# Meta rows in four column tiles, the third tile's routing head by head beside the queries, and kept low parts fetched by SyncE

## The chip, the cores and the metric

The kernel runs on one core of one Trainium2 chip. The metric is the time of one execution on the device in microseconds (us), as the median of several runs. One execution was also recorded by the hardware profiler; every duration of a single instruction below comes from that one.

## What the reference computes

512 tokens of width 1024 go through two blocks. The first block has two layers. In each, 16 learned "meta" rows stand ahead of the tokens as rows of the same sequence:

```python
h = concatenate([meta, x], axis=1)                  # 16 + 512 rows of 1024
for l in range(2):
    xn = rmsnorm(h)
    proj = xn @ w_in[l] + b_in[l]                   # c_h, c_b, c_c, c_z, r_q, r_k, r_v, r_z, g_a, g_b
    y_a = short_conv_branch(...)                    # gated convolution, then @ w_conv_out
    y_b = retention_branch(r_q, r_k, r_v, r_z)      # 4 heads: rope, decay, scores, values of 512 columns
    y = (sigmoid(g_a) * y_a + sigmoid(g_b) * y_b) @ w_o[l]
    h = h + rmsnorm(y)
h = h[:, 16:]
```

The second block is a gated linear attention and then PEER, a layer of 16384 one-neuron experts, worked out for tiles of 128 tokens:

```python
q = (xb @ w_q).reshape(128, 8, 2, 128)              # 8 heads, two key sets each
s = einsum('thpd,hpnd->thpn', q, sub_keys)
s_top, i_top = top_k(s, 16)                         # 16 of 128 keys, in each of the 16 sets
cand = s_top[:, :, 0, :, None] + s_top[:, :, 1, None, :]
best, pos = top_k(cand.reshape(128, 8, 256), 16)    # 16 of the 256 pairs
expert = take_along_axis(cand_idx, pos)             # looked up by position
act = gelu(einsum('td,thkd->thk', xb, u[expert]))   # 128 rows of peer_u for each token
out = einsum('thk,thkd->td', softmax(best) * act, v[expert])
```

## The kernel before, in words

**Passes.** The tokens are worked through in two passes of 256. Pass 0 carries the 16 meta rows along (272 columns in all), pass 1 does not. A pass is: first-block layer 0, layer 1 (norm, 48 convolution products, four heads, merge), then the second block's attention and its queries, head by head. The experts of pass 0 (tiles 0 and 1 of 128 tokens) are worked on beside the products of pass 1, and those of pass 1 (tiles 2 and 3) behind its last product.

**Order.** Each engine's program is written out by hand; there is no scheduler. The expert work is a list, `STEPS`, of routing parts, rows, token groups and finishing steps. Up to its index `BESIDE` it is dealt out beside the products at a pace, the rest follows the products. `ISSUES`, made from it by `issue_order`, is the order in which GpSimd issues its gathers: a "row" m is a gather of 128 expert rows of peer_u (into `US` or, behind the products, into `RAW`, the weight buffers that are free by then), whose dot product with the tokens VectorE takes (L1422); a "token group" is four gathers of peer_v for one token of each of four column tiles (into `US`, `VC` or `VD`, L2050) with a sum on TensorE (`tokens_sum`, L639). GpSimd works this list strictly in order, and waits at each entry for its indices and its buffer.

**Products.** A weight matrix comes as halves of 128x1024 values. SyncE loads a half to `RAW`; ScalarE rounds it to the high part `WH` (L971); VectorE makes the low part `WL` (L1387); TensorE multiplies each pair of operands in three fp32r matmuls (high x high, low x high, high x low). `product_T` (L584 to L586) puts the weights' columns on the partitions, `product_rows` (L604 to L606) the tokens. For the last 12 halves, `KEPT`, the low part is stored in pass 0 and fetched back in pass 1 by a DMA that GpSimd issues (L2077).

**A head** of the first block on TensorE (`heads`): four query-key products, the turned output of the head before, the value products (two of 256 columns, each for two tiles of 128 tokens, and in pass 0 for the meta rows again as a third tile of 24 matmuls), `out_rows` of the head before, the scores (L712, L720), four z products, the sums over values. VectorE has in the same order the normed output of the head before (L1663), the rotation (L1701 to L1709), two low parts for the second value product, and the bias of the values (L1727, L1734). The merge multiplies by w_o with four such row products; layer 0 needs the meta rows of it as well. ScalarE squares the result for the norm (L1203, meta rows L1209).

**Routing** of a tile on VectorE: `top_keys` finds the 16 best of 128 in each key set (L1460 to L1472: two sweeps of 8), then over all heads at once the part `cand` casts the indices (L1492) and adds the 256 pairs, `top` searches the pairs of two heads, `eq` looks the keys up in four parts (L1510 and others), `weights` writes the indices `IDX` and starts the softmax. For tile 2 the key searches of its 8 heads go beside the queries of pass 1, and everything else behind them.

## Time and profile before

| | |
|---|---|
| three runs | 3462.86, 3460.02, 3456.37 us |
| median | 3460.02 us |
| the profiled execution | 3461.34 us, of which the profile's span is 3460.0 us |
| mean granted TensorE clock | 0.86 |
| TensorE matmuls (PE) busy | 2596.3 us, 75% |
| VectorE (DVE) busy | 2132.5 us, 62% |
| ScalarE (ACT) busy | 1089.7 us, 31% |
| GpSimd (POOL) busy | 1180.7 us, 34% |

Times of single instructions belong to the profiled execution, whose whole time is 1.3 us above its span. The shares of busy time are means over the whole span, and the stages have different limits: TensorE's share is nearly full while the products run and low behind them, GpSimd's is the other way round. What one stage is worth is therefore read from that stage.

### The profile page before, as it was taken

How to read it: one execution, taken by the hardware profiler on the slowest of the kernel's cores; microseconds unless marked ns; L12 is line 12 of the kernel's file. 1: busy time of each engine (PE TensorE's matmuls, PEld its weight loads, DVE VectorE, ACT ScalarE, POOL GpSimd, SP SyncE). 2: the span in 40 equal slices, each digit the busy share in tenths (PEclk: the TensorE clock that was granted, in tenths of full speed). 3: DMA queues.
4: the chain of work that ended last, by engine and by line, in shares of the span. 5: the costliest groups of instructions: out<-in, count | busy, mean ns of one | idle time of the engine just before them, and what ended most of it. 6: DMA issues, size and time to landing. Idle time of an engine off the chain costs nothing.

```text
span 3460.0 us, 46954 instructions
## 1 busy us (share of the span) xinstructions
PE 2596.3 (75%) x19064; PEld 2186.7 (63%) x19064; DVE 2132.5 (62%) x3904; ACT 1089.7 (31%) x1575; POOL 1180.7 (34%) x1040
## 2 busy tenths in 40 slices
PE   7999989999889867999879999887986100333354
PEld 6999789989878767988779877676674000000010
DVE  5555556545547699998878767663546788444300
ACT  4434445444452333444344434343132000000000
POOL 0000000000000002466435555432604677777575
PEclk9999999999999988999889999998987555555577
DMA  5554345554543546899879999886957889999898
GB/s 170 181 162 156 127 160 157 186 162 148 169 143 119 183 149 225 335 352 332 298 266 402 406 402 372 325 325 234 406 197 259 318 270 381 373 410 409 336 409 352
DMA packets 262518, 931.28 MB, mean 269 GB/s; under 512 B 31968, under 2 KB 33664, under 8 KB 261792
## 3 DMA queue, kind: packets, MB, share of 16 engines
q0 software_dynamic: 149184, 543.23, 40.9%
q1 hardware_dynamic: 113120, 385.07, 32.7%
q8 instruction: 151, 2.47, 0.3%
q14 instruction: 63, 0.52, 0.0%
HBM read 906.02 MB, written 22.15 MB: 268 GB/s over the span
## 4 chain that ended last, share of the span: by engine, by line
PE 53%; DVE 18%; POOL 14%; issue 7%; DMA 4%; ACT 4%; SPq 0%; DVEq 0%; ACTq 0%; POOLq 0%
PE PS L584 11%; PE PS L586 11%; PE PS L585 11%; POOL US L2050 4%; POOL RAW L2039 4%; DVE WL L1387 3%; PE PS L604 3%; PE PS L741 3%; PE PS L605 3%; PE PS L606 3%; PE PS L639 3%; POOL US L2039 3%; DMA US<-in_peer_v,IDXT 2%; POOL VC L2050 2%; DVE US L1422 2%
## 5 line engine op out<-in xcount | busy, mean ns | idle before, releaser
L2039 POOL DMA_INDIRECT US<-in_peer_u,IDX x360 | 484.8, 1347 | 1766.2 <-DVE GW L1530 1312.0
L584 PE MATMUL PS<-XH,WH 128*128 128x256 f32 (+1 forms) x3136 | 908.6, 290 | 63.8 <-DVE WL L1387 41.8
L585 PE MATMUL PS<-XL,WH 128*128 128x256 f32 (+1 forms) x3136 | 898.5, 287 | 0.0
L586 PE MATMUL PS<-XH,WL 128*128 128x256 f32 (+1 forms) x3136 | 898.5, 287 | 0.0
L1387 DVE TENSOR_TENSOR WL<-RAW,WH 128x1024 fp32r<-128x1024 f32 x604 | 726.3, 1218 | 128.4 <-ACT WH L971 127.0
L971 ACT ACTIVATE WH<-RAW 128x1024 fp32r<-128x1024 f32 x616 | 641.0, 1051 | 425.9 <-PE PS L606 216.7
L584 PEld LDWEIGHTS PS<-XH,WH 128*128 128x128 f32 x3136 | 602.5, 192 | 105.7 <-issue 54.1
L586 PEld LDWEIGHTS PS<-XH,WL 128*128 128x128 f32 x3136 | 603.1, 192 | 0.0
L585 PEld LDWEIGHTS PS<-XL,WH 128*128 128x128 f32 x3136 | 601.8, 192 | 0.0
L2050 POOL DMA_INDIRECT US<-in_peer_v,IDXT x368 | 382.0, 1038 | 293.2 <-PE PS L639 120.0
L639 PE MATMUL PS<-US,BED 128*32 128x512 f32 x1472 | 227.8, 748 | 202.3 <-DMA US<-in_peer_v,IDXT 202.2
L1422 DVE CUSTOM_DVE_ANT_0 US<-US,HNA 128x1024 f32<-128x1024 f32 x256 | 307.5, 1217 | 21.2 <-DMA US<-in_peer_u,IDX 20.7
L639 PEld LDWEIGHTS PS<-US,BED 128*32 128x32 f32 x1472 | 46.0, 125 | 342.7 <-issue 209.0
L604 PE MATMUL PS<-WH,XH 128*128 128x256 f32 x768 | 224.6, 292 | 39.6 <-DVE WL L1387 39.6
L1422 DVE CUSTOM_DVE_ANT_0 RAW<-RAW,HNB 128x1024 f32<-128x1024 f32 x152 | 184.5, 1224 | 111.6 <-DMA RAW<-in_peer_u,IDX 107.8
L606 PE MATMUL PS<-WH,XL 128*128 128x256 f32 x768 | 221.2, 288 | 0.0
L605 PE MATMUL PS<-WL,XH 128*128 128x256 f32 x768 | 221.1, 288 | 0.0
L2039 POOL DMA_INDIRECT RAW<-in_peer_u,IDX x152 | 167.4, 1101 | 59.7 <-issue 43.9
L1422 DVE CUSTOM_DVE_ANT_0 US<-US,HNB 128x1024 f32<-128x1024 f32 x104 | 126.4, 1224 | 96.8 <-DMA US<-in_peer_u,IDX 94.3
L604 PEld LDWEIGHTS PS<-WH,XH 128*128 128x128 f32 x768 | 150.7, 196 | 48.3 <-issue 47.8
L626 PE MATMUL PS<-I,AC 128*128 128x128 f32 x4 | 1.5, 373 | 225.5 <-DVE GW L1430 225.5
L584 PE MATMUL PS<-RH,WH 128*128 128x256 f32 (+1 forms) x512 | 149.5, 292 | 14.5 <-DVE RL L1676 14.5
(287 smaller groups left out, 4206.4 us busy)
## 6 DMA issues: line engine op xcount, KB each, us to landing
RAW<-in_halves SPq DMA_DIRECT2D x616, 512.0 KB, 4.5
low<-WL SPq DMA_DIRECT2D x12, 512.0 KB, 6.1
WL<-low POOLq DMA_DIRECT2D x12, 512.0 KB, 4.8
US<-in_peer_v,IDXT POOLq DMA_INDIRECT x368, 8.8
US<-in_peer_u,IDX POOLq DMA_INDIRECT x360, 8.1
rows<-HW SPq DMA_DIRECT2D x10, 512.0 KB, 3.8
HW<-in_x SPq DMA_DIRECT2D x8, 512.0 KB, 5.5
DT<-in_decay SPq DMA_DIRECT2D x16, 256.0 KB, 4.9
```

The lines of the kernel that those rows point to most:

```text
L584: mm(PS[:, i, 0:hi - lo], wh[:, k, cols], xh[:, k, lo:hi], start=k == 0, stop=False)
L585: mm(PS[:, i, 0:hi - lo], wh[:, k, cols], xl[:, k, lo:hi], start=False, stop=False)
L586: t = mm(PS[:, i, 0:hi - lo], wl[:, k, cols], xh[:, k, lo:hi], start=False, stop=k == nk - 1)
L604: mm(o, xh[:, k, a:a + 128], wh[:, :, k, :], start=k == 0, stop=False)
L605: mm(o, xh[:, k, a:a + 128], wl[:, :, k, :], start=False, stop=False)
L606: t = mm(o, xl[:, k, a:a + 128], wh[:, :, k, :], start=False, stop=k == 7)
L639: t = mm(ACC[gb % 2][32 * c:32 * c + 32, 512 * h:512 * h + 512], weight_at(v, c), SETS[q][:, c, 512 * h:512 * h + 512], start=i == 0, stop ...
L971: do(WH[:, j % NSPLIT, :], RAW[:, j % NRAW, :], ACT.Copy).then_inc(*sig("hi_done").by(j))
L1387: e.tensor_tensor(WL[:, j % NSPLIT, :], RAW[:, j % NRAW, :], f32(WH[:, j % NSPLIT, :]), ALU.subtract).then_inc(*sig("lo_done").by(j))
L1422: e.tensor_tensor_reduce(row_at(m), row_at(m), normed[gb // 2][:, gb % 2, :], 1.0, 0.0, ALU.mult, ALU.add, AC[:, gb % 2, n:n + 1]).then_in ...
L2039: go(out=row_at(m), out_offset=None, in_=d["peer_u_2"], in_offset=bass.IndirectOffsetOnAxis(ap=IDX[:, gb % 2, n:n + 1], axis=0)).then_inc( ...
L2050: go(out=SETS[q][:, c, :], out_offset=None, in_=d["peer_v_2"], in_offset=bass.IndirectOffsetOnAxis(ap=IDXT[:, gb % 2, t:t + 1], axis=0)).t ...
```

## The change

**Meta rows.** In pass 0 the 24 matmuls for the meta rows of a value product (16 products: 4 heads, 2 layers, 2 column halves) and of w_o in layer 0 (4 products) become `product_meta`: 8 fp32 matmuls straight from `RAW`, with the meta rows' fp32 columns (`XM`, `YM`, copied by ScalarE, the columns beyond 16 set to zero) as stationary operands of 32 columns in four column tiles; each tile sums two of the eight parts of the inner dimension. ScalarE copies the four partial sums (`VS`, `WS`), and `fold` adds the four tiles with one more matmul against a matrix of ones and zeros. It stands in front of the full product now, not behind; the fold of the values stands behind the scores, and the bias behind it. SyncE reuses a half of `RAW` only when `product_meta` has read it.

**Routing.** For tile 2 the work behind the key searches is done head by head beside the queries (`early`): the pairs of a head, the search of the pairs of the head before together with the key search, with heads 4 and 5 the look-up for heads 0 to 3, and then the indices of rows 256 to 319. Behind the queries stay the last head's search, the look-up for heads 4 to 7 and the weights. The list is rewritten to go with it: rows 256 and on stand between the parts of the routing, and their issue may come ten steps ahead.

**Low parts.** SyncE issues the fetch of the kept low parts, under another name of the same memory (`WLB`).

```diff
     n = BESIDE_TOKENS
+    m = 256
     for k, part in enumerate(route_parts(2)):
         steps += [part, tokens[n]] + ([finish[0]] if k == 1 else []) + ([close[0]] if k == 3 else [])
+        if k % 2 == 0:
+            steps += rows[m:m + 2]
+            m += 2
         n += 1
     for k, part in enumerate(route_parts(3)):
-        steps += [part] + rows[256 + 2 * k:258 + 2 * k] + tokens[n:n + 1 if n < 64 else n]
-        n = min(n + 1, 64)
-    m = 256 + 2 * len(route_parts(3))
+        steps += [part] + rows[m:m + 2]
+        if k % 2 == 0 and n < 64:
+            steps.append(tokens[n])
+            n += 1
+        m += 2
...
+def indexed_at(m):
+
+    if m // 128 == 2:
+        return BESIDE if m % 128 < HALF_TILE else STEPS.index(("route", 2, ("eq", 3), ROUTE_COST))
+    return ROUTED[m // 128]
...
-            made, ahead = ROUTED[n // 128], 11 if n < 136 else 4
+            made, ahead = indexed_at(n), 11 if n < 136 else 10 if 256 <= n < 256 + HALF_TILE else 4
...
+            def product_meta(done, out, key, x):
+
+                j = half[0]
+                i = bank(out, *key)
+                for n in range(2):
+                    pe.wait_ge(*dma(f"raw_in{(j + n) % NRAW}").at(j + n))
+                w = RAW[:, j % NRAW:j % NRAW + 2, :].rearrange("p h (k n) -> p h k n", k=8)
+                for n in range(2):
+                    for c in range(4):
+                        t = mm(PS[32 * c:32 * c + 32, i, 0:256], x[:, 2 * c + n, :], w[:, :, 2 * c + n, :],
+                               start=n == 0, stop=n == 1)
+                t.then_inc(*done.by(*key))
+                raw_used[j] = raw_used[j + 1] = (done, key)
+                experts(beats.more(1.0))
+
+            def fold(done, out, key, parts):
+
+                i = bank(out, *key)
+                pe.wait_ge(*sig("fold_set").at())
+                mm(PS[0:NM, i, 0:parts.shape[-1]], FOLD[:, :], parts, start=True, stop=True).then_inc(*done.by(*key))
...
                         for n in range(2):
-                            product_rows(sig("mm_v"), sig("vv_done"), (p, h, n), XH, XL, [xo, xo + 128], g == 1)
                             if g == 0:
-                                product_rows(sig("mm_vm"), sig("vm_done"), (p, h, n), XH, XL, [0])
+                                pe.wait_ge(*sig("fold_set").at())
+                                pe.wait_ge(*sig("xm_done").at(p, 1))
+                                product_meta(sig("mm_vm"), sig("vs_done"), (p, h, n), XM)
+                            product_rows(sig("mm_v"), sig("vv_done"), (p, h, n), XH, XL, [xo, xo + 128])
                     if h > 0:
                         out_rows(p, h - 1)
                     if h == 4:
                         break
                     scores(p, h)
+                    if g == 0:
+                        pe.wait_ge(*sig("vs_done").at(p, h, 1))
+                        fold(sig("mm_vf"), sig("vm_done"), (p, h), VS[:, :, :].rearrange("p a b -> p (a b)"))
...
+                if p == 0:
+                    pe.wait_ge(*sig("ym_done").at(p, 7))
                 for n in range(4):
-                    product_rows(sig("mm_wo"), sig("y2_done"), (p, n), YH, YL, [xo, xo + 128], p != 0)
+                    if p == 0:
+                        product_meta(sig("mm_wom"), sig("ws_done"), (p, n), YM)
+                    product_rows(sig("mm_wo"), sig("y2_done"), (p, n), YH, YL, [xo, xo + 128])
                     if n == 2:
                         beats.pace = PACE["none"]
-                    if p == 0:
-                        product_rows(sig("mm_wom"), sig("y2m_done"), (p, n), YH, YL, [0])
+                    for m in ([n - 1] if n else []) + ([3] if n == 3 else []) if p == 0 else []:
+                        pe.wait_ge(*sig("ws_done").at(p, m))
+                        fold(sig("mm_wof"), sig("y2m_done"), (p, m), WS[:, m % 2, :])
...
+                            if g == 0:
+                                act.wait_ge(*sig("mm_vm").at(p, h, n))
+                                if h > 0:
+                                    act.wait_ge(*sig("mm_vf").at(p, h - 1))
+                                do(VS[:, n, :], PS[:, banks.of(sig("vs_done"), p, h, n), 0:256], ACT.Copy).then_inc(
+                                    *sig("vs_done").by(p, h, n))
...
+            def early(h):
+
+                src, vals, idx = top_of[0][0:3]
+                dve.wait_ge(*sig("sc_done").at(1, h, 0))
+                after_own()
+                top16([(src[:, n, :], vals[:, n, :], idx[:, n, :]) for n in (2 * h, 2 * h + 1)]
+                      + ([top_of_head(2, h - 1)] if h > 0 else []))
+                candidates(2, h, h + 1)
+                if h == 4:
+                    lookup(2, 0, 0, 4)
+                    lookup(2, 1, 0, 4)
+                elif h == 5:
+                    lookup(2, 2, 0, 4)
+                    lookup(2, 3, 0, 4)
+                    indices(2, 0, 4)
...
-                pool.wait_ge(*sig("indexed").at(gb))
+                pool.wait_ge(*sig("indexed").at(gb, 4 if gb == 2 and n < HALF_TILE else 8))
...
+            def low_parts_back(upto):
+
+                while back[0] < min(upto, 2 * HALVES):
+                    j = back[0]
+                    back[0] += 1
+                    if j - HALVES in KEPT:
+                        done, key = freed_by.get(j - NSPLIT, (None, None))
+                        if done is not None:
+                            sp.wait_ge(*done.at(*key))
+                        q = (j - HALVES) % NSPLIT
+                        sp.wait_ge(*dma(f"low_kept{q}").at(max(i for i in KEPT if i % NSPLIT == q)))
+                        go(WLB[:, j % NSPLIT, :], d["low"][KEPT.index(j - HALVES)]).then_inc(
+                            *dma(f"low_in{j % NSPLIT}").by(j))
```

The first place is TensorE in head 0 of layer 0, at the border from the query-key products (272 columns) to the value products; `PS` is PSUM, `WH` and `WL` the parts of the weights, `XH` and `XL` those of the normed input. Before:

```order
L585 MATMUL PS<-XL,WH 128x272
L586 MATMUL PS<-XH,WL 128x272
L604 MATMUL PS<-WH,XH 128x256
L605 MATMUL PS<-WL,XH 128x256
L606 MATMUL PS<-WH,XL 128x256
```

And in the changed kernel:

```order
L611 MATMUL PS<-XL,WH 128x272
L612 MATMUL PS<-XH,WL 128x272
L650 MATMUL PS<-RAW,XM 32x256 x8
L630 MATMUL PS<-WH,XH 128x256
L631 MATMUL PS<-WL,XH 128x256
L632 MATMUL PS<-WH,XL 128x256
```

Eight matmuls from `RAW` stand ahead of the first full product. Behind the scores of the same head (L760, L768), where the z products follow, there is one instruction more than before, the fold:

```order
L760 MATMUL PS<-QK 128x256 x2
L760 MATMUL PS<-QK 128x128 x2
L768 MATMUL PS<-QK 16x272 x2
L660 MATMUL PS<-VS,FOLD 16x512
L610 MATMUL PS<-XH,WH 128x272
```

In this place the fold waits for ScalarE's second copy, and the first z product stands behind it.

The second place is GpSimd around the last query product of pass 1; `IDXT` are the indices of token groups, `IDX` those of rows, and x4 is one token group or four rows. Before:

```order
L2050 DMA US<-in_peer_v,IDXT 128x1024 x88
L2077 DMA WL<-low 128x1024 x12
L2050 DMA VD<-in_peer_v,IDXT 128x1024 x4
L2050 DMA US<-in_peer_v,IDXT 128x1024 x8
L2050 DMA VD<-in_peer_v,IDXT 128x1024 x4
L2050 DMA US<-in_peer_v,IDXT 128x1024 x4
L2050 DMA VC<-in_peer_v,IDXT 128x1024 x4
L2050 DMA US<-in_peer_v,IDXT 128x1024 x4
L2050 DMA VC<-in_peer_v,IDXT 128x1024 x4
L2050 DMA VD<-in_peer_v,IDXT 128x1024 x4
L2050 DMA US<-in_peer_v,IDXT 128x1024 x4
L2039 DMA US<-in_peer_u,IDX 128x1024 x4
```

And in the changed kernel:

```order
L2184 DMA US<-in_peer_v,IDXT 128x1024 x88
L2173 DMA US<-in_peer_u,IDX 128x1024 x4
L2184 DMA VD<-in_peer_v,IDXT 128x1024 x4
L2184 DMA US<-in_peer_v,IDXT 128x1024 x4
L2173 DMA RAW<-in_peer_u,IDX 128x1024
L2184 DMA US<-in_peer_v,IDXT 128x1024 x4
L2173 DMA RAW<-in_peer_u,IDX 128x1024 x3
L2184 DMA VC<-in_peer_v,IDXT 128x1024 x4
L2184 DMA VD<-in_peer_v,IDXT 128x1024 x4
L2173 DMA RAW<-in_peer_u,IDX 128x1024 x2
L2173 DMA US<-in_peer_u,IDX 128x1024 x2
```

Rows 256 to 259 (the first x4 of `in_peer_u`) stood behind ten token groups, and stand now ahead of the first of them; the following rows and token groups alternate. The 12 low parts are gone from this queue.

The third place is VectorE beside one head of the queries in pass 1; `SC` are the scores, `TV` and `TI` the best keys and their positions, `BV_146` and `BP` those of the pairs. Before, a key set's search is five rows for each head:

```order
L1460 MAX TV<-SC 128x8 x2
L1463 MAX_INDEX TI<-TV,SC 128x8 x2
L1466 MATCH_REPLACE SC<-TV,SC 128x128 x2
L1469 MAX TV<-SC 128x8 x2
L1472 MAX_INDEX TI<-TV,SC 128x8 x2
```

And in the changed kernel, for one head:

```order
L1536 MAX TV<-SC 128x8 x2
L1536 MAX BV_146<-SC 128x8
L1539 MAX_INDEX TI<-TV,SC 128x8 x2
L1539 MAX_INDEX BP<-BV_146,SC 128x8
L1542 MATCH_REPLACE SC<-TV,SC 128x128 x2
L1542 MATCH_REPLACE SC<-BV_146,SC 128x256
L1545 MAX TV<-SC 128x8 x2
L1545 MAX BV_146<-SC 128x8
L1548 MAX_INDEX TI<-TV,SC 128x8 x2
L1548 MAX_INDEX BP<-BV_146,SC 128x8
L1569 CAST TF<-TI 128x32
L1570 TENSOR_TENSOR SC<-TV 128x256
```

The single rows between the pairs are the search among the pairs of the head before; the last two are the cast and the sums of this head.

## Rows read from the trace of the kernel before

**Rows 1.** Busy time by stretch (stretch, length, engines, clock, DMA share, GB/s), pass 0.

```profile
30.00:985.00 955.00, 905.80 (x6924) 862.64 (x6925) 524.39 (x800) 427.64 (x593) 0.00 (x0) 0.97 0.51 162
```

**Rows 2.** The same view, three stretches of the value products, head 1, layer 0.

```profile
240.90:246.70 5.80, 5.80 (x50) 5.80 (x50) 4.62 (x11) 2.06 (x2) 0.00 (x0) 1.00 0.02 6
246.70:249.50 2.80, 2.80 (x25) 2.75 (x24) 2.70 (x5) 0.00 (x0) 0.00 (x0) 1.00 0.00 0
249.50:251.50 2.00, 0.15 (x2) 0.00 (x0) 2.00 (x3) 1.75 (x2) 0.00 (x0) 1.00 0.61 164
```

**Rows 3.** TensorE's waits, 177 to 418 us (total, times, longest), value products.

```profile
PE PS L604 <- DVE WL L1387: 5.6, 3, 1.9
```

**Rows 4.** Timeline of VectorE (start, duration, operation, wait before it), head 1.

```profile
240.27 1.66 DVE L1663 SCALAR_TENSOR_TENSOR Z<-PS,GNG,Z 128x256 f32<-128x256 f32 x4 [3.13 <-PE PS L683]
...
249.07 2.35 DVE L1387 TENSOR_TENSOR WL<-RAW,WH 128x1024 fp32r<-128x1024 f32 x2
```

**Rows 5.** Timeline of TensorE and VectorE, head 0 of layer 0.

```profile
189.72 0.28 PE L604 MATMUL PS<-WH,XH 128*128 128x256 f32 x1
...
190.44 0.73 DVE L1701 TENSOR_TENSOR RP<-QK,CS 128x544 f32<-128x544 f32 x1 [3.88 <-ACT QK L1136]
...
194.63 2.35 DVE L1387 TENSOR_TENSOR WL<-RAW,WH 128x1024 fp32r<-128x1024 f32 x2
```

**Rows 6.** Timeline of TensorE, a pair of token sums between products.

```profile
2434.78 1.92 PE L639 MATMUL PS<-US,BED 128*32 128x512 f32 x16
```

**Rows 7.** Busy time by stretch, ahead of the merge of layer 1.

```profile
948.20:950.90 2.70, 0.00 (x0) 0.00 (x0) 2.18 (x5) 1.70 (x3) 0.00 (x0) 0.92 0.61 170
950.90:954.30 3.40, 3.31 (x17) 3.34 (x18) 1.98 (x2) 1.61 (x3) 0.00 (x0) 0.56 0.65 242
```

**Rows 8.** Timeline of ScalarE, end of the merge of layer 0.

```profile
508.73 0.39 ACT L1203 ACTIVATE JY<-PS 128x256 f32<-128x256 f32 x1 [3.32 <-PE PS L606]
...
511.58 0.37 ACT L1209 ACTIVATE JY<-PS 16x256 f32<-16x256 f32 x1 [1.87 <-PE PS L606]
```

**Rows 9.** Timeline of VectorE, queries of pass 1 and behind them.

```profile
2615.49 0.49 DVE L1460 MAX8 TV<-SC 128x8 f32<-128x128 f32 x2 [3.59 <-ACT SC L1349]
...
2622.06 0.49 DVE L1460 MAX8 TV<-SC 128x8 f32<-128x128 f32 x2 [3.59 <-ACT SC L1349]
...
2634.71 0.29 DVE L1492 CAST TF<-TI 128x256 f32<-128x256 uint32 x1
...
2637.24 0.75 DVE L1460 MAX8 BV<-SC 128x8 f32<-128x256 f32 x2
...
2641.58 0.75 DVE L1460 MAX8 BV<-SC 128x8 f32<-128x256 f32 x2
...
2659.45 2.29 DVE L1510 TENSOR_TENSOR SC<-BF,IO 128x2048 f32<-128x2048 f32 x1
...
2697.47 1.23 DVE L1422 CUSTOM_DVE_ANT_0 US<-US,HNB 128x1024 f32<-128x1024 f32 x1 [16.23 <-DMA US<-in_peer_u,IDX]
...
2930.23 1.23 DVE L1422 CUSTOM_DVE_ANT_0 RAW<-RAW,HNB 128x1024 f32<-128x1024 f32 x1
```

**Rows 10.** Timeline of GpSimd, the same stretch.

```profile
2627.56 1.01 POOL L2050 DMA_INDIRECT VD<-in_peer_v,IDXT  x1 [12.59 <-PE PS L586]
...
2660.91 1.65 POOL L2050 DMA_INDIRECT VC<-in_peer_v,IDXT  x1 [6.75 <-DMA out<-VC]
...
2690.76 0.93 POOL L2039 DMA_INDIRECT US<-in_peer_u,IDX  x1 [0.30 <-issue]
```

**Rows 11.** Busy time by stretch, behind the products.

```profile
2690.70:2798.40 107.70, 12.44 (x64) 2.29 (x64) 94.12 (x264) 0.31 (x1) 65.14 (x52) 0.55 0.77 274
2816.00:2930.00 114.00, 0.00 (x0) 0.00 (x0) 97.19 (x157) 0.00 (x0) 89.32 (x81) 0.50 0.98 367
2960.00:3250.00 290.00, 101.57 (x448) 17.28 (x448) 138.18 (x224) 1.38 (x6) 220.85 (x227) 0.52 1.03 410
```

**Rows 12.** DMA issues (count, KB each, us to landing), kept low parts.

```profile
WL<-low POOLq DMA_DIRECT2D x12, 512.0 KB, 4.8
```

More of the change, by code:

```diff
@@ L32 @@
 STRIP = 32
+HALF_TILE = 64
 def route_parts(gb):
+    if gb == 2:
+        return [("route", gb, part, ROUTE_COST) for part in (("last", 0), ("eq", 0), ("eq", 1), ("eq", 2), ("eq", 3),
+                                                             ("weights", 0))]
     parts = [(("late", g), ROUTE_COST) for g in range(8)] if gb == 3 else []
@@ L159, in issue_order @@
         out.append((max(s - ahead, made + 1, free + 1), kind, n))
-    return sorted(out, key=lambda issue: issue[0])
+    return sorted(out, key=lambda issue: issue[:2])
 ISSUES = issue_order()
@@ L368, in two_blocks @@
         US = put("US", [128, SLOTS, 1024])
+        first = top[0] - 4096
+        XM, YM = (at(name, [128, 8, 32], F32, first + 1024 * n) for n, name in enumerate(("XM", "YM")))
+        VS = at("VS", [128, 2, 256], F32, first + 2048)
+        WS = at("WS", [128, 2, 256], F32, first - 4096)
+        FOLD = at("FOLD", [128, NM], F32, first - 2048)
         IDX = put("IDX", [128, 2, 128], U32)
@@ L591, in product_T, with product_rows @@
                 experts(beats.more(nk / 8))
-            def product_rows(done, out, key, xh, xl, starts, last=True):
+            def product_rows(done, out, key, xh, xl, starts):
                 j = half[0]
@@ L609, in product_rows @@
                     experts(beats.more(1.0))
-                if last:
-                    freed_by[j] = freed_by[j + 1] = (done, key)
-                    half[0] += 2
+                freed_by[j] = freed_by[j + 1] = (done, key)
+                half[0] += 2
+            def product_meta(done, out, key, x):
[15 more added lines that the diff above has]
+                mm(PS[0:NM, i, 0:parts.shape[-1]], FOLD[:, :], parts, start=True, stop=True).then_inc(*done.by(*key))
             def experts(span):
@@ L1497, in route @@
                 elif part == "top":
                     after_own()
-                    top16([(cand[:, k + q, :], bv8[:, k + q, :], bp[:, k + q, :]) for q in range(2)])
-                elif part == "eq" and k % 2 == 0:
-                    flat_bp = bp[:, :, :].rearrange("p h k -> p (h k)")
-                    if k == 0:
-                        after_own()
-                        e.tensor_scalar(BI[:, 0, :], flat_bp, 4, None, ALU.logical_shift_right).then_inc(*step.by())
-                        e.tensor_scalar(BI[:, 1, :], flat_bp, 15, None, ALU.bitwise_and).then_inc(*step.by())
-                        after_own()
-                        e.tensor_copy(BF[:, :, :], BI[:, :, :]).then_inc(*step.by())
+                    top16([top_of_head(gb, k), top_of_head(gb, k + 1)])
+                elif part == "last":
@@ L1517, in route @@
-                    after_own()
-                    e.tensor_reduce(EF[:, k // 2, :], eq2, AX.X, ALU.add).then_inc(*step.by())
+                    first = 4 if gb == 2 else 0
+                    lookup(gb, k, first, 8)
+                    if k == 3:
+                        indices(gb, first, 8)
                 else:
+                    bv8 = top_of[gb % 2][4]
                     gw = GW[:, gb % 2, :].rearrange("p (h k) -> p h k", h=8)
-                    after_own()
                     if gb > 1:
@@ L2052, in tokens_in @@
                            *dma(f"v_in{q}").by(v, c))
-            follow, half, issued, back = Follow(beats), [0], [0], [0]
+            follow, half, issued = Follow(beats), [0], [0]
             def issues(upto):
@@ L2064, in issues @@
                         tokens_in(n)
-            def low_parts(upto):
-                while back[0] < upto:
-                    j = back[0]
-                    back[0] += 1
-                    if j - HALVES in KEPT:
-                        done, key = freed_by.get(j - NSPLIT, (None, None))
-                        if done is not None:
-                            pool.wait_ge(*done.at(*key))
-                        q = (j - HALVES) % NSPLIT
-                        pool.wait_ge(*dma(f"low_kept{q}").at(max(i for i in KEPT if i % NSPLIT == q)))
-                        pool.e.dma_start(WL[:, j % NSPLIT, :], d["low"][KEPT.index(j - HALVES)].bitcast(R32)).then_inc(
-                            *dma(f"low_in{j % NSPLIT}").by(j))
             def beat(n=1):
@@ L2148, in sync_program @@
             go = sp.e.dma_start
-            follow, loaded, half, kept = Follow(beats), [0], [0], [0]
+            follow, loaded, half, kept, back = Follow(beats), [0], [0], [0], [0]
             def loads(upto):
@@ L2172, in take @@
                 low_parts(half[0] + 1)
+                low_parts_back(half[0] + 3)
             def beat():
```

156 lines of the change are left out of this document (107 added, 49 removed).

## The prediction

> **What bounds the kernel now.** I began with busy time by stretch and asked of each stretch which engine is never idle. From 30 to 985 us, the first pass of the two first-block layers, TensorE is busy 905.80 of 955 us at 0.97 of its clock, VectorE 524.39, and GpSimd not at all [rows 1]: this stretch costs what TensorE's instructions cost, plus TensorE's few waits. After the last query product (about 2627 us) it is the other way round: TensorE is nearly idle and the gathers of GpSimd and the VectorE work that feeds on them set the pace [rows 9 to 11]. The change puts its first part into the first stretch and its second around the border to the last, so each is summed from its own stretch.
>
> **Meta rows: what is removed.** Of the four row products of the values in each head, the two for the 16 meta rows are 24 matmuls each. In head 1 of layer 0 the full product takes 5.8 us (x50 in the window), the meta product 2.8 [rows 2], or 0.117 a matmul. There are 2 of them in 4 heads of 2 layers, and 4 in the merge of layer 0: 20 x 2.8 = 56 us of TensorE.
>
> **What is added.** Each becomes 8 fp32 matmuls of 256 columns in four column tiles. The nearest row is the token sums: 16 matmuls of 512 columns in the same four tiles, between fp32r products, take 1.92 us [rows 6]; a half of that in columns and a half in count gives 0.48, and 0.12 for changing over: 0.6 us. Four of those stand side by side, so that one matmul of 512 columns alone is 1.92 / 4 = 0.48, one of 256 columns 0.24; if the four tiles did not overlap here, 8 x 0.24 would be 1.9 us. I take 0.6, since the row is of the same tiles. The fold over the four tiles is one matmul of 512 columns in the heads, 0.5 us, and of 256 in the merge, 0.3 with the change over. So the naive gain is 56 - 20 x 0.6 - 8 x 0.5 - 4 x 0.3 = 38.8 us.
>
> **What waits next.** That is not what I expect, because of the second value product. In heads 1 to 3 it already waits: between 249.5 and 251.5 TensorE works 0.15 of 2.0 us [rows 2], and in all three heads of layer 0 the wait ends with the low part made by VectorE (5.6 us in 3 waits) [rows 3]. VectorE's chain there is fixed by the end of the query-key products: it starts on the normed output at 240.27, goes on to the rotation, and only then makes two low parts, 249.07 plus 2.35 [rows 4]. None of that waits for the meta product, so removing the first of the two (246.7 to 249.5) only makes this wait longer: from 1.9 to about 3.6 us, the new meta products of 0.6 lying one before and one inside. Then the clock: an idle stretch of 2.7 us ahead of the merge of layer 1 is followed by 3.4 us at a granted clock of 0.56, in which 17 matmuls run [rows 7], where at 0.117 each 28 would; that is some 1.4 us lost. A wait of 3.6 us will meet this in most heads; I take 1.2 us each (bounds 0 and 1.9). So a head of 1 to 3 gains the second meta product alone: 2.8 - 0.5 (fold) - 1.2 = 1.1 us, 6 heads, 7 us. In head 0 there is no normed output to turn; the rotation starts at 190.44 and two low parts end at 196.98 [rows 5], and TensorE would arrive at 196.7 (a full product of 5.8 and a meta product of 0.6 on each side of it, the first at about 189.7): a wait of 0.3. 5.6 - 1.2 - 0.3 - 0.5 = 3.6, two heads, 7 us. What hides the copy of the partial sums on ScalarE and the bias on VectorE is the work of out_rows and the z products between them; a wait there would cost about a square's 0.4 [rows 8] and an addition of like size a head, 0.8.
>
> In the merge, 4 x 2.8 - 4 x 0.6 - 2 x 0.3 = 8.2 us go, but the end becomes longer. Now the squares of the last full product (508.73) are done while its meta product runs, and one square of the meta rows (511.58, 0.37) is left [rows 8]. Afterwards two squares, a copy, a fold and two more squares follow the last full product one behind the other: five operations at 0.37 to 0.39, the two folds of 0.3 and the turns between the engines, 3.2 us in place of 0.6. 8.2 - 2.6 leaves 5.6. Two extra copies of meta columns delay each norm by 0.2 us or so: 0.5 off. Part one: 7 + 7 + 5.6 - 0.5 = 19. Of the small waits that I have put at nothing each can only take from it, so I take 18 us; bounds 6 (the clock costs 1.9 in every head, and the tiles do not overlap) and 36 (no wait for the low parts).
>
> **Routing of the third tile.** The searches of one key set stand 6.57 us apart (2615.49, 2622.06) and wait 3.59 of that: a pair costs 2.98 us [rows 9]. Two candidate heads cost 4.34 us (2637.24 to 2641.58), so one more head beside a search is 2.17, its eighth of the candidate sums some 0.5: 5.65 us a head, still under the pace. With heads 4 and 5 come the look-ups for four heads, half-sized operations of 2.29 / 2 us, six of them, and small ones: 8.3 us. From head 4's start at 2615.49 the first 64 rows' indices are thus ready at 2615.5 + 2 x 5.65 + 8.3 = 2635.1, and VectorE leaves the queries at 2646.4 instead of 2634.7, 11.7 us later. What it no longer has to do then: the candidates 2.5 (2634.71 to 2637.24), 3.5 of 4 pairs 15.2, half of six look-ups 6.9, small ones 0.4: 25.0 us. Net 13.3. And the wait of 16.23 us before the first dot product at 2697.47 goes [rows 9]: row 256 is issued at 2690.76, behind the gathers of ten token groups from 2627.56 on [rows 10]; now rows 256 to 259 stand right behind the indices, and 6.7 us from issue to dot product [rows 9, 10] brings them in at 2642, before VectorE comes for them. 29.5 us by VectorE.
>
> **Can the gathers follow?** Up to row 385, the last before tile 2's weights, 130 rows and 12 groups of 4 tokens are left: 178 gathers. They start at 2635.1 instead of 2627.56 [rows 10], since token group 52 now stands behind row 259. At 290 / 227 = 1.28 us each [rows 11] the last is issued at 2863, at 114 / 81 = 1.41 us [rows 11], the rate while VectorE multiplies almost without pause, at 2886. A wait for the buffer of tile 0's output (6.75 now [rows 10]) may be 10. With 7.9 us from issue to the end of the dot product [rows 9, 10] that is 2871 to 2904, against VectorE's 2931.5 [rows 9] - 29.5 = 2902. Both limits meet; the gain is 27.5 to 29.5. I take 28, bounds 12 (further waits in the queue, where every gather behind a blocked token group is late) and 36. The GPSIMD Engine Reference of the Trainium skill (Specifications) says that GpSimd's way to SBUF is shared with VectorE and that VectorE instructions with two SBUF inputs contend with it. The dot product has two, and the two rates here agree with that; by this rule alone the 1.41 would hold throughout and the gain be 27.5.
>
> **Low parts by SyncE.** Nothing: GpSimd's next gather after them starts at 2627.56 behind TensorE, not behind them [rows 10]. They land 4.8 us after issue [rows 12], and three query products of 24 matmuls lie between, some 8 us; if SyncE issued them so late that this cover were gone, each of the 12 would cost up to those 4.8, but SyncE has few loads left to wait for there.
>
> **The sum.** The profiled execution took 3461.3 us (span 3460.0); the median of the three runs is 3460.0, 1.3 lower. 3461.3 - 18 - 28 = 3415.3; as a median **3414 us**.
>
> **Rivals.** *Gathers bound the end.* If the queue is the limit from 2635 on, its later start of 7.5 us is a loss and the second part is worth 0 to 12: 3460 - 18 - 6 = 3436. For it: GpSimd's rate of 1.41; against it: between 2690.7 and 2798.4 it issued 52 gathers in 107.7 us [rows 11], 1.28 x 52 = 67 us of work, so over a third of its time was free. 15 in 100.
> *The meta products pay in full.* Should the second value product not wait for VectorE, heads 1 to 3 gain 4.0 each instead of 1.1: 36 + 28 gives 3396. Against it: [rows 3, 4]. 11 in 100.
> *Slower: VectorE falls behind in the queries.* Row 256 now stands ahead of token groups 52 and on in GpSimd's queue, so each us by which the head-by-head work exceeds its sum stops all gathers for one. 28 us late the second part is worth nothing, 46 us late all is; that needs 8 us more in each of heads 0 to 5, that is 13.6 instead of 5.65. At 60 us late: 3474. Against it: [rows 9], where the same operations are timed. 4 in 100.
> *No change to be measured*, both parts lost in waits: 4 in 100.
>
> **How the numbers follow.** The forecast holds 66 in 100: its own range is 18 (6 to 26) and 28 (16 to 36), 3400 to 3438. With most of the gather rival and of the full payment the range is 3393 to 3442. Faster by over 0.2% (7 us, about what a measurement of this kernel tells from none): 0.66 + 0.15 + 0.11 = 0.92; within it 0.04; slower 0.04.
>
> **What would show it.** In head 1 of layer 0: a meta product of 0.6 us; a wait of 3 to 4 us before the second value product, ended by the low part, and a granted clock near 0.5 behind it in most heads; the queries' start 15 to 20 us earlier. Indices for rows 256 on 8 us after the last query product, the first dot product within 25 us of it, where it is 70 now; row 385's dot product 28 us nearer to it; gathers at 1.3 to 1.4 us without gaps between. It is wrong if the meta product takes 2 us, if the wait ahead of the second value product doesn't grow, or if GpSimd's gaps stay.

## The result, and the profile after

The changed kernel takes 3415.23 us (median of 4 runs, 3403.84 to 3417.88) against 3459.81 us of the kernel before: a ratio of 0.9865, 95% interval 0.9841 to 0.9889. The forecast was 3414 us. The profiled execution took 3415.24 us, span 3413.9 us. One kernel's executions lie further apart than the three runs of before suggest: over all sets of runs that kernel ranged from 3445 to 3480 us, and its median moved between 3453 and 3460.

Where the 46.0 us between the two spans come from is read from the start of each stage's first matmul in the timeline of TensorE (the last two lines: the end of row 385's dot product, and the span). The lead is by how much the changed kernel is earlier at that point:

| stage | before | after | lead |
|---|---|---|---|
| first head, layer 0 | 177.62 | 175.86 | 1.8 |
| merge, layer 0 | 448.38 | 442.44 | 5.9 |
| layer 1 | 525.77 | 515.83 | 9.9 |
| merge, layer 1 | 925.28 | 909.40 | 15.9 |
| second block, pass 0 | 987.71 | 970.57 | 17.1 |
| queries, pass 1 | 2574.41 | 2554.48 | 19.9 |
| row 385 done | 2931.5 | 2887.5 | 43.9 |
| end | 3460.0 | 3413.9 | 46.0 |

Some 20 us stand ahead of the last product and 26 behind it. The stretches of the value products in head 1 of layer 0, in the view of busy time by stretch (columns as in [rows 1]), after:

```profile
237.50:243.50 6.00, 6.00 (x53) 5.72 (x48) 4.75 (x11) 2.33 (x3) 0.00 (x0) 1.00 0.56 175
243.50:247.30 3.80, 1.08 (x17) 0.42 (x16) 3.77 (x5) 2.27 (x3) 0.00 (x0) 1.00 0.29 87
247.30:250.70 3.40, 3.34 (x17) 3.38 (x18) 2.78 (x3) 0.00 (x0) 0.00 (x0) 0.57 0.95 316
```

The second row lies between the two full products: TensorE's meta product is its 1.08 us, and the rest is a wait. In the third row the granted clock is 0.57 and 17 matmuls run in 3.4 us, as in [rows 7]. TensorE's waits in the heads of layer 0 (total, times, longest), and that wait in the timeline, answer [rows 3]:

```profile
PE PS L630 <- DVE WL L1463: 8.2, 3, 2.8
```

```profile
247.36 0.36 PE L630 MATMUL PS<-WH,XH 128*128 128x256 f32 x1 [2.78 <-DVE WL L1463]
```

The three waits are longer than before (8.2 us, were 5.6), and VectorE's chain in the same head is that of [rows 4], shifted by 4.2 us with all that precedes it:

```profile
236.06 1.66 DVE L1787 SCALAR_TENSOR_TENSOR Z<-PS,GNG,Z 128x256 f32<-128x256 f32 x4 [3.13 <-PE PS L731]
...
244.86 2.35 DVE L1463 TENSOR_TENSOR WL<-RAW,WH 128x1024 fp32r<-128x1024 f32 x2
```

What the new operations cost, in the timeline of TensorE in head 0 (ahead of the first full product, and behind the scores):

```profile
187.83 0.29 PE L612 MATMUL PS<-XH,WL 128*128 128x272 f32 x1
188.05 1.07 PE L650 MATMUL PS<-RAW,XM 128*32 128x256 f32 x16
189.05 0.38 PE L630 MATMUL PS<-WH,XH 128*128 128x256 f32 x1
...
203.11 1.09 PE L768 MATMUL PS<-QK 128*16 128x272 f32 x4
204.04 1.02 PE L660 MATMUL PS<-VS,FOLD 128*16 128x512 f32 x2
204.99 0.39 PE L610 MATMUL PS<-XH,WH 128*128 128x272 f32 x1
```

The program has 8 matmuls in a meta product and one in the fold; the trace has 16 and 2. A meta product moves the next start by 189.05 - 187.83 - 0.12 = 1.10 us.

At the end of the queries, VectorE and GpSimd, after (the indices of rows 256 to 319, the first and the last of the dot products 256 to 385; the first gather, and the wait for the buffer that is being written out), answering [rows 9, 10]:

```profile
2614.79 0.20 DVE L1614 CAST IDX<-EF 128x64 uint32<-128x64 f32 x1
...
2628.16 1.21 DVE L1498 CUSTOM_DVE_ANT_0 US<-US,HNB 128x1024 f32<-128x1024 f32 x1
...
2886.30 1.23 DVE L1498 CUSTOM_DVE_ANT_0 RAW<-RAW,HNB 128x1024 f32<-128x1024 f32 x1 [1.00 <-DMA RAW<-in_peer_u,IDX]
```

```profile
2615.25 0.94 POOL L2173 DMA_INDIRECT US<-in_peer_u,IDX  x1 [105.09 <-DVE IDX L1614]
...
2648.69 0.94 POOL L2184 DMA_INDIRECT VC<-in_peer_v,IDXT  x1 [7.11 <-DMA out<-VC]
```

The last query product ends at 2607.3. The first dot product has no wait ahead of it; the last waits for its gather. Busy time by stretch, up to the last of these gathers and in a later stretch, after:

```profile
2659.00:2760.00 101.00, 31.00 (x144) 5.30 (x136) 88.89 (x242) 0.54 (x2) 80.75 (x67) 0.58 0.96 357
2760.00:2880.00 120.00, 0.00 (x0) 0.00 (x0) 103.51 (x169) 0.00 (x0) 94.70 (x84) 0.50 0.98 361
2917.00:3207.00 290.00, 99.92 (x452) 17.48 (x456) 138.14 (x224) 1.39 (x6) 221.09 (x227) 0.55 1.03 409
```

GpSimd issues a gather each 1.51 and 1.43 us, one right behind the other, where before it issued 52 in 107.7 us; far behind, 227 in 290 us, the rate is what it was [rows 11].

### The profile page after: what moved, and what is told of

Its sections match the earlier page's. It is cut to its first block, busy times and chain, and to the rows that moved or that the text cites. A ratio compares the mean times of both kernels' runs of the same rounds, so it can differ in the third digit from the quotient of the medians.

```text
span 3413.9 us, 46777 instructions
## 1 busy us (share of the span) xinstructions
PE 2574.6 (75%) x18928; PEld 2143.8 (63%) x18928; DVE 2135.6 (63%) x3924; ACT 1095.9 (32%) x1607; POOL 1176.4 (34%) x1028
## 3 DMA queue, kind: packets, MB, share of 16 engines
q8 instruction: 150, 2.46, 0.3%
## 4 chain that ended last, share of the span: by engine, by line
PE 54%; DVE 16%; POOL 16%; issue 7%; ACT 4%; DMA 4%; SPq 0%; DVEq 0%; ACTq 0%
PE PS L610 11%; PE PS L612 11%; PE PS L611 11%; POOL RAW L2173 4%; POOL US L2184 4%; PE PS L630 3%; DVE WL L1463 3%; PE PS L789 3%; POOL US L2173 3%; PE PS L631 3%; PE PS L632 3%; PE PS L687 3%; DMA US<-in_peer_v,IDXT 2%; POOL VC L2184 2%; POOL VD L2184 2%
## 5 line engine op out<-in xcount | busy, mean ns | idle before, releaser
L610 PE MATMUL PS<-XH,WH 128*128 128x256 f32 (+1 forms) x3136 | 908.4, 290 | 64.2 <-DVE WL L1463 39.3
L612 PE MATMUL PS<-XH,WL 128*128 128x256 f32 (+1 forms) x3040 | 871.7, 287 | 0.0
L610 PEld LDWEIGHTS PS<-XH,WH 128*128 128x128 f32 x3136 | 602.8, 192 | 109.2 <-issue 51.9
L612 PEld LDWEIGHTS PS<-XH,WL 128*128 128x128 f32 x3040 | 585.1, 192 | 0.0
L630 PE MATMUL PS<-WH,XH 128*128 128x256 f32 x640 | 192.6, 301 | 44.0 <-DVE WL L1463 44.0
L631 PE MATMUL PS<-WL,XH 128*128 128x256 f32 x640 | 188.4, 294 | 0.0
L632 PE MATMUL PS<-WH,XL 128*128 128x256 f32 x640 | 188.3, 294 | 0.0
L630 PEld LDWEIGHTS PS<-WH,XH 128*128 128x128 f32 x640 | 129.8, 203 | 58.4 <-issue 55.9
L610 PE MATMUL PS<-RH,WH 128*128 128x256 f32 (+1 forms) x512 | 149.2, 291 | 14.5 <-DVE RL L1800 14.5
L611 PE MATMUL PS<-RL,WH 128*128 128x256 f32 (+1 forms) x512 | 148.3, 290 | 0.0
```

The lines of the kernel that those rows point to most:

```text
L610: mm(PS[:, i, 0:hi - lo], wh[:, k, cols], xh[:, k, lo:hi], start=k == 0, stop=False)
L611: mm(PS[:, i, 0:hi - lo], wh[:, k, cols], xl[:, k, lo:hi], start=False, stop=False)
L612: t = mm(PS[:, i, 0:hi - lo], wl[:, k, cols], xh[:, k, lo:hi], start=False, stop=k == nk - 1)
L630: mm(o, xh[:, k, a:a + 128], wh[:, :, k, :], start=k == 0, stop=False)
L631: mm(o, xh[:, k, a:a + 128], wl[:, :, k, :], start=False, stop=False)
L632: t = mm(o, xl[:, k, a:a + 128], wh[:, :, k, :], start=False, stop=k == 7)
```

## The experiments

Ratios are to the kernel before, run on the same chip (3459.5, 3457.4 and 3453.3 us in the three sets). They are estimated from the runs of both, with a 95% interval in brackets, and are not the quotient of the two medians; differences in us are between medians. A difference to the changed kernel crosses sets, and the kernel before's median moved by up to 6.5 us between sets.

**The parts apart.** Three kernels hold one part each; their edits are the pieces of the diff shown above. The first holds `product_meta` and `fold` with all that serves them:

> The kernel before with the first part of the change alone (meta rows in four column tiles and their fold). Theory: this part is the lead of TensorE at the end of pass 0, 17.1 us in the profile of the changed kernel, of which 1.8 us stand ahead of the first product and are chance; so 3443 to 3446 us, and the lead of 14 to 17 us must still stand at the first query product of pass 1. Rival: beside pass 1 the expert work eats part of a lead, and the other parts restored it; then 3450 or more. By the naive sum of the prediction (38.8 us) it would be 3421.

Measured: 3437.95 us, ratio 0.9938 (0.9917 to 0.9959), 21.5 us. In its profile the lead at the second block is 16.6 us, 1.2 of it ahead of the first head; 15.4 are left, the same 15.4 as in the changed kernel (17.1 - 1.8), and 16.0 still stand at the queries of pass 1. The median is better than expected by 5 us; the expected times reach into its interval, the rival's do not.

The second holds the routing and the order of rows and token groups:

> The kernel before with the second part alone (third tile's routing beside the queries, rows and token groups in the new order; low parts fetched by GpSimd as before). Theory: it is worth the 26.1 us by which the stretch behind the last product is shorter in the profile of the changed kernel: 3432 to 3436 us; indices for rows 256 on come 8 us after the last query product. Rival: the low parts, still in GpSimd's queue, stand in front of the gathers of the rows or of TensorE: then a wait of up to 4.8 us for each of the 12 and more than 3440.

Measured: 3433.09 us, ratio 0.9912 (0.9879 to 0.9944), 26.4 us, as expected; first gather 7.9 us behind the last product. The low parts in GpSimd's queue did no harm. This kernel has the pass 0 of before, and still its lead falls by 1.9 us between the first head and the second block; so a lead read from one profile is good to some 2 us.

The third has only the fetch by SyncE:

> The kernel before with the third part alone (kept low parts fetched by SyncE). Theory: nothing, 3457 to 3463 us, since GpSimd's gathers behind the low parts wait for TensorE, not for them. Rival: GpSimd's queue is relieved and the token groups beside the second block's products come earlier: the changed kernel has there 2.9 us of its lead; then 3456 to 3457.

Measured: 3457.15 us, ratio 0.9989 (0.9968 to 1.001): no difference that can be measured, and theory and rival both lie in the interval. The 3.3 us of lead that the changed kernel wins in pass 1 between the start of the second block and the queries (TensorE waits 14.2 us for token groups there, not 17.0) can be put down to no part: over the profiles here that stretch gives between 0.0 and 7.3 us, 1.0 in this one, and 3.9 in a kernel with no part of the change (the kernel before with its low parts first, below).

**The wait ahead of the second value product.** VectorE makes the two low parts before the rotation, not behind it:

```diff
                     if h < 4:
+                        if g == 0:
+                            splits(half[0] + 4)
                         rope(p, h)
```

> The changed kernel, with the two low parts of the second value product made ahead of the rotation on VectorE, in pass 0. Theory: the wait of 3.3 to 3.8 us before that product comes from VectorE's order alone, and the fall of the clock behind it (1.5 us in five of six heads) from the wait. The low parts are then ready at about 243 us in head 1 of layer 0, before the first value product ends at 243.6; six heads give 2.7 us of wait and in five 1.5 us of clock: 24 us, 3390 to 3393 us. Rival 1: the wait is for ScalarE's high part, not for VectorE's order: the same wait with another name, 3415. Rival 2: the wait goes and the clock falls anyway: 16 us, 3399.

Measured: 3391.99 us, ratio 0.9787 (0.9748 to 0.9826), 23.2 us less than the changed kernel. VectorE and TensorE in its timeline, head 1 of layer 0:

```profile
240.72 2.35 DVE L1463 TENSOR_TENSOR WL<-RAW,WH 128x1024 fp32r<-128x1024 f32 x2
243.00 0.72 DVE L1825 TENSOR_TENSOR RP<-QK,CS 128x544 f32<-128x544 f32 x1
```

```profile
244.56 0.39 PE L630 MATMUL PS<-WH,XH 128*128 128x256 f32 x1
```

No wait is left, in this head or in the five others, and no half clock behind it. In the profile these six heads are 23.0 us shorter than in the changed kernel. The cause was VectorE's order; rivals 1 and 2 fall. The same edit in the kernel before:

> The kernel before, with the two low parts of the second value product made ahead of the rotation on VectorE in pass 0, and nothing else. Theory: the six waits of 1.7 to 1.9 us in heads 1 to 3 go, 11.7 us together, and no more, since no clock is lost there in the profile of before: 3447 to 3450 us. With the changed kernel's gain from the same edit (about 23 us) this says that the wait ate half of what the meta rows give. Rival: the edit gives as much here as there (23 us, 3437); then it has nothing to do with the meta products.

Measured: 3442.97 us, ratio 0.9955 (0.9937 to 0.9973), 14.4 us, 4 us better than expected; in the profile the lead at the second block is 12.4 us, 2.4 of it ahead of the first head, so 10.0. The rival's 23 lie outside the interval (9 to 22). Between the two kernels with the edit the lead at the second block is (37.3 - 1.7) - (12.4 - 2.4) = 25.6 us: that is the worth of the meta rows once nothing waits, against 15.4.

And the edit in both passes (`splits` without the condition on `g`):

> The changed kernel with the low parts ahead of the rotation in both passes. Theory: in pass 1 the second value product waits 2.3 to 6.6 us in six heads of the profile of before, partly for VectorE's order, partly for dot products of rows that lie between; if the order is the larger part, 10 to 20 us more than with pass 0 alone: 3372 to 3382 us. Rival: beside pass 1 the expert work sets the pace and VectorE is full; then what is gained in a head is lost in the next wait: 3388 to 3396 us.

Measured: 3380.47 us, ratio 0.9761 (0.9731 to 0.979), inside the theory's range. TensorE's waits for low parts in the heads of pass 1 (total, times, longest), the changed kernel and then this one:

```profile
PE PS L630 <- DVE WL L1463: 29.2, 8, 6.6
```

```profile
PE PS L610 <- DVE WL L1463: 6.3, 4, 3.3
PE PS L630 <- DVE WL L1463: 6.2, 4, 2.6
```

29.2 us become 12.5, of which a part has moved to other products (L610). Its lead grows from 36.7 us at the start of pass 1 to 53.9 at the last product; with the edit in pass 0 alone it stays (36.9 and 36.7). By whole times the intervals of the two kernels overlap.

**The price of a meta product.** The loop over `n` ends after the first four matmuls (`range(1)`), so the meta rows are summed over half of the inner dimension only.

> The changed kernel with the second four of the eight matmuls of each meta product left out, so that the meta rows are summed over half of the inner dimension only. The trace of the changed kernel shows the eight matmuls of the program as sixteen, and 1.09 us from the end of the work ahead of them to the start of the full product, where the prediction had 0.6. Theory: these 1.09 us are eight matmuls at 0.13 us and next to nothing for changing over between the forms, so that with four matmuls 0.55 to 0.6 us are left. Rival: changing over is the larger part; then 0.8 us or more are left. The whole time is not the question here (3412 to 3418 us).

In its timeline:

```profile
188.16 0.29 PE L612 MATMUL PS<-XH,WL 128*128 128x272 f32 x1
188.38 0.64 PE L650 MATMUL PS<-RAW,XM 128*32 128x256 f32 x8
188.95 0.38 PE L630 MATMUL PS<-WH,XH 128*128 128x256 f32 x1
```

188.95 - 188.16 - 0.12 = 0.67 us, where it was 1.10. Four matmuls are 0.43, so eight are 0.86, and 0.24 are left over whatever their number, if the rest goes by count: more than "next to nothing", less than the rival had. The TensorEngine Tiling (Array Packing) page of the Trainium skill (Key Properties) says that a change of tiling mode drains TensorE; the constant 0.24 us agree with it, without showing that it is this. In head 1 the 0.43 us saved in each of two meta products bought nothing: the wait there is 3.62 us where it was 2.78, and the second full product again starts 11.85 us behind the end of the query-key products, as in the changed kernel (11.86) and in the kernel before (11.85); with the low parts first it is 9.01. The whole time, of one run, was 3408.35 us, below the expected 3412 to 3418; one run cannot settle that.

**The gathers.** Two token groups that need no new index go ahead of row 256 (`moved` takes an entry of `ISSUES` and puts it in ahead of another):

```diff
+moved("tokens", 52, ("row", 256))
+moved("tokens", 53, ("row", 256))
```

> The changed kernel with token groups 52 and 53 ahead of row 256 in GpSimd's queue, so that gathers start with the last query product as in the kernel before, and not 8 us later with the indices. Theory: from the last product to row 385 the queue is the limit (178 gathers at 1.45 us; VectorE waits 27 us for them in all): six gathers come into a time that is empty now, and row 385 is about 7 us earlier: 3407 to 3410 us. Rival: VectorE is the limit there; rows 256 to 259 come 2 us later and VectorE waits for them: 3415 to 3418 us.

Measured: 3410.85 us, ratio 0.9859 (0.9827 to 0.9891), not to be told from the changed kernel. Gathers start 0.3 us behind the last product, but the timeline of GpSimd shows where the gain goes:

```profile
2609.33 0.93 POOL L2195 DMA_INDIRECT VD<-in_peer_v,IDXT  x1 [97.21 <-PE PS L623]
...
2647.12 1.90 POOL L2195 DMA_INDIRECT VC<-in_peer_v,IDXT  x1 [12.29 <-DMA out<-VC]
```

The wait for the buffer that is written out is 12.3 us, not 7.1. That release is not set by the queue: SyncE issues the write of `out` 35.2 us behind the last product here as in the changed kernel, when VectorE has finished tile 0. The changed kernel and then this one:

```profile
2642.47 0.34 SPq L2329 DMA_DIRECT2D out<-VC  x1
```

```profile
2644.23 0.34 SPq L2340 DMA_DIRECT2D out<-VC  x1
```

So 2.4 of the 7.6 us are left behind it (the 29th gather is issued 49.4 us behind the last product, not 51.8). My theory had looked at the queue's rate and not at the wait in its middle. The other edit goes at that wait:

```diff
+moved("tokens", 56, ("tokens", 55))
+for m in range(264, 268):
+    moved("row", m, ("tokens", 55))
```

> The changed kernel with token group 55, whose buffer is still being written out (7.1 us of wait in GpSimd's queue), moved behind token group 56 and rows 264 to 267. Theory: the queue is the limit up to row 385 and the wait of 7.1 us vanishes into the ten gathers put ahead: 3407 to 3410 us. Rival: token group 55 comes later, its sum with it, and with the sum the buffers of the following groups: the wait only moves, 3414 to 3418 us.

Measured: 3409.08 us, ratio 0.985 (0.9824 to 0.9877). The wait is gone:

```profile
2652.01 1.20 POOL L2196 DMA_INDIRECT VC<-in_peer_v,IDXT  x1 [0.31 <-issue]
```

Its 29th gather comes 6.5 us earlier, row 385 10 us earlier, of which the rate of the gathers made the rest. But in two kernels whose gathers have the changed kernel's order, the one with the routing alone and the one with half of each meta product, row 385 ends 271.7 and 270.9 us behind the last product, not 280.2. VectorE in their timelines:

```profile
2896.51 1.23 DVE L1440 CUSTOM_DVE_ANT_0 RAW<-RAW,HNB 128x1024 f32<-128x1024 f32 x1
```

```profile
2876.97 1.22 DVE L1498 CUSTOM_DVE_ANT_0 RAW<-RAW,HNB 128x1024 f32<-128x1024 f32 x1
```

So the place of row 385 in one profile shows neither of the two edits (273.2 and 270.2 us). The place of the 29th gather does: it is issued 50.5 to 51.8 us behind the last product in the five kernels with that order, and 45.3 here. Both together:

> The changed kernel with both new places in GpSimd's queue: token groups 52 and 53 ahead of row 256, and token group 55 behind rows 264 to 267. Alone they bring row 385 nearer to the last product by 7.0 and 10.0 us. Theory: the queue is still the limit, 178 gathers at 1.41 us from 0.3 us on are 251 us and row 385 ends some 8 us later, at 260 to 264 us behind the last product instead of 280; 3400 to 3406 us. Rival: VectorE, which waits 27 us in all, becomes the limit on the way; then not nearer than 268 us and 3406 to 3410 us.

Measured: 3402.72 us, ratio 0.9854 (0.9832 to 0.9875). Row 385 ends 267.5 us behind the last product: between the theory (260 to 264) and the rival (268). The 29th gather comes 9.9 us earlier; there, the out buffer still costs 4.7 us, since the queue is now early for it a second time. VectorE's waits for gathers are 15.9 us, so it is still the queue that leads; they were 27.5 in the changed kernel, but 18.9 and 17.7 in the two kernels above with its order. By whole time none of the three edits of the queue can be told from the changed kernel: their intervals overlap its own.

All edits together:

> The changed kernel with the low parts of the second value product ahead of the rotation in both passes and with both new places in GpSimd's queue. Theory: the edits lie in stretches that do not touch (TensorE's products, and the gathers behind them), so the gains add: 35 us of the first and 10 to 14 of the second, 3366 to 3372 us. Rival: the second edit's gain depends on where the token sums stand when the products end, which the first moves; then 3374 or more.

Measured: 3367.49 us, ratio 0.9742 (0.9723 to 0.9761), as expected, and the fastest of all: 48 us below the changed kernel, or 41 when each is set against the kernel before of its own set. So the gains add to within some us, and no closer.

## Why the prediction was right, step by step

The sum (46 us) met the measured 44.6 within its noise, but its terms were less good than their sum, and that they made it up so closely was in part luck.

**Meta product: the step that failed.** The prediction took [rows 6] and said: "a half of that in columns and a half in count gives 0.48". [Rows 6] is not a pair of token sums, as its heading has it, but one: an fp32 matmul of the program stands twice in the trace. Two rows of the page after say so, 368 gathers being 92 token groups, each with 8 matmuls in `tokens_sum`:

```profile
L2184 POOL DMA_INDIRECT US<-in_peer_v,IDXT x368 | 388.7, 1056 | 283.2 <-PE PS L687 116.0
...
L687 PE MATMUL PS<-US,BED 128*32 128x512 f32 x1472 | 232.4, 761 | 225.4 <-DMA US<-in_peer_v,IDXT 225.4
```

1472 / 92 = 16 recorded, 8 written. So the half in count was not there to take: 1.92 / 2 = 0.96 us, and 1.10 was measured where I had 0.6. Its 0.12 for changing over came from no row; the left-over above is 0.24. The fold of 512 columns, from the same misreading 0.5, moves the z products by 0.86 (from the end of the value products to the first of them are 3.12 us, were 2.26).

**What waits next: right in mechanism, smaller in size.** The wait ahead of the second value product was to grow from 1.9 to 3.6 us; it grew to 2.7 and 2.8 in layer 0 and to 2.3 and 2.4 in layer 1 (1.7 to 1.9 before), short of the 3 to 4 named as a sign, since two meta products, each 0.5 us dearer than priced, lie ahead of it and in it. The clock behind it falls in five of six heads and costs 1.5 us there (1.2 predicted on the mean of six). So a head of 1 to 3 gives 0.5 us where the clock falls, 2.0 where not; six give 4.4 us (7 predicted). The two heads 0 give 2.46 each, no wait for a low part among it (3.6 each). The merge of layer 0 with its norm gives 4.0 (5.1). Sum 13.3 us where I took 18, inside the bounds 6 and 36. What made the lead 20 nevertheless is 1.8 us ahead of the first head, 0.9 us ahead of the merges, 1.3 in the merge of layer 1 (the half clock of [rows 7], which lies inside that merge, does not come), and the 3.3 us beside the second block, less 0.5 lost on the way. No experiment puts these down to the change; that they filled the gap was luck.

*The meta products pay in full* (36 us) was ruled out by the right row, but its price was wrong too: without the wait they give 25.6.

The end of the merge is as drawn: two squares, a copy, a fold and two squares in a row, in the timeline of ScalarE after (compare [rows 8]):

```profile
499.59 0.38 ACT L1273 ACTIVATE JY<-PS 128x256 f32<-128x256 f32 x1 [3.77 <-PE PS L632]
...
500.47 0.38 ACT L1280 ACTIVATE WS<-PS 128x256 f32<-128x256 f32 x1
...
501.54 0.37 ACT L1285 ACTIVATE JY<-PS 16x256 f32<-16x256 f32 x1 [0.36 <-PE PS L660]
```

From 499.59 to the end of the last square are 2.3 us; one square fits in while the fold is waited for, so 3.2 was too long.

**Routing: right.** Indices were due 7.8 us behind the last product (2635.1 against 2627.3): the first gather comes at 7.9. The first dot product was to need no wait: none, at 20.8 us; VectorE was to come for it at 19.1. The parts fit too: beside the queries VectorE takes 5.4 us a head (5.65 predicted) and 8.5 for the look-ups (8.3).

**Can the gathers follow: right that both limits meet; the queue's was the one.** Row 385 came nearer to the last product by 24.0 us, the end by 26.1 (28 predicted). VectorE waits for gathers up to the end, so its own 29.5 us were not reached. Its waits for them between the last product and row 385 (total, times, longest), before and after:

```profile
DVE US L1422 <- DMA US<-in_peer_u,IDX: 22.7, 13, 16.2
DVE RAW L1422 <- DMA RAW<-in_peer_u,IDX: 13.2, 16, 2.3
```

```profile
DVE RAW L1498 <- DMA RAW<-in_peer_u,IDX: 19.2, 22, 8.1
DVE US L1498 <- DMA US<-in_peer_u,IDX: 8.3, 13, 1.3
```

The wait of 16.2 us ahead of the first dot product went, but the other waits for gathers grew from 19.7 to 27.5; all else that VectorE does or waits for there became 15.6 us shorter (13.3 predicted). The out buffer's wait was 7.1 (10 allowed), the rate 1.48 us a gather from the 29th on (1.41 allowed). Among nine profiled executions with this order or nearly this the rate lies between 1.42 and 1.49, and over 150 gathers that is 10 us, which may be much of the scatter of the medians. VectorE's own work up to row 385 is 249 to 251 us in all nine, and its waits for gathers are 8 to 28: the queue sets the end in each. The 24.0 us are thus one draw; with row 385 as in the two kernels above it would be 32.5 or 33.3, more than VectorE alone was to give. The GPSIMD Engine Reference of the Trainium skill (Specifications) says that GpSimd's way to SBUF is shared with VectorE, whose instructions with two SBUF inputs contend for it; of the rate of gathers it says nothing. The rows would fit it (1.28 where VectorE is busy 138 of 290 us, 1.43 at 103.5 of 120), but no run here changed VectorE's load alone, so the cause of the rate, and of its scatter, stays open.

*Gathers bound the end* (3436) had the right queue and the wrong size. *VectorE falls behind in the queries* did not happen.

**Low parts by SyncE: right**, nothing measurable.

## What to carry to other kernels

Before pricing an instruction from a grouped row, count how many the program issues for it: a matmul that stands twice in the trace halves or doubles a price that is scaled by count. When work is taken from an engine in front of a wait for another engine, look up what that wait ends on: here what the first removed product freed, 2.84 us, went into the two new meta products and into wait to the last hundredth (the next product starts 11.86 us behind the query-key products, as before), and moving two VectorE instructions ahead of six others gave back as much again as the removal itself had (in TensorE's lead at the second block 20 us against 15, in whole times 23 against 21.5). In a queue that is worked strictly in order, starting earlier is worth only what lies ahead of the next fixed release.

## What was not expected of the hardware

The clock. In layer 1 two heads of the changed kernel have the same wait within 0.1 us (2.4 and 2.3); behind it the clock stays up in the first and falls in the second. Busy time by stretch, the wait and what follows it, head 1 and head 2:

```profile
723.20:726.40 3.20, 0.84 (x16) 0.26 (x8) 3.17 (x5) 2.21 (x3) 0.00 (x0) 1.00 0.32 104
726.40:729.80 3.40, 3.35 (x28) 3.38 (x29) 2.77 (x3) 0.00 (x0) 0.00 (x0) 1.00 0.87 286
783.50:786.70 3.20, 0.87 (x17) 0.29 (x9) 3.17 (x5) 2.24 (x3) 0.00 (x0) 1.00 0.37 102
786.70:790.10 3.40, 3.40 (x17) 3.40 (x18) 2.72 (x3) 0.00 (x0) 0.00 (x0) 0.56 0.82 294
```

28 matmuls in 3.4 us against 17. In the kernel with the routing alone, whose heads are those of before, it falls behind waits of 1.8 us in two of six heads, and in the kernel with the low parts alone in two of six again (not the same two in layer 0); in the profile of before behind none of them. So the length of a wait does not settle whether the clock falls; what does, these runs do not show.
